# Depthwise convolution of a 31-tap layer shared between VectorE and a ScalarE and GpSimd pair, with three context units moved into norms

## The diff under test

Chunks 6 and 7 of the convolution leave VectorE. ScalarE multiplies each tap (an activation with the tap's weight as scale) into a place in the tile Y, or for tap 0, with the bias, into U; GpSimd adds the products to U, and also does the gating product of the two chunks. ScalarE's products stand between its copies of context units: taps 0 to 4 before the first copy, then four taps behind each copy. VectorE keeps chunks 0 to 5, with its partial sums in U in SBUF as before. The last three of the twelve context units leave this stage: one each is computed in n1 and n6 in place of keep_busy and around the wait for the factor's diagonal, and one behind the statistics of n3. The context tile UC is loaded back ahead of n6 rather than during the second feed-forward layer, and one of four tiles is no longer parked in DRAM.

```diff
-EARLY = 12
+EARLY = 9
+FILLS = ("fill_n1", "fill_n3", "fill_n6")
+POOL_CHUNKS = (6, 7)
...
+            def fill(n, first, end):
+                u, g = context_unit(n), SLAB_AT[FILLS[n - EARLY], 0]
+                w = slab(g).rearrange("p (k n) -> p k n", k=KT)
+                if first == 0:
+                    slab_loaded(pe, g)
+                    unit_half(pe, u - UNIT_BANKS, 2)
+                for i in range(first, end):
+                    j, k = i // KT, i % KT
+                    ins = nc.tensor.matmul(half_of(u, j), w[:, k, j * P:(j + 1) * P], UC[:, k, :],
+                                           start=(k == 0), stop=(k == KT - 1))
+                if end == 2 * KT:
+                    ins.then_inc(sem(f"unit{u % UNIT_BANKS}"), 1)
...
-                unit_half(pe, u - UNIT_BANKS, 2)
-                keep_busy(u, 2)
+                fill(n, 0, 4)
                 pe.wait_ge(sem(name + "_diag"), before(name + "_diag") + 1)
                 nc.tensor.matmul(banks[STAT][:, 0:T], ones, RS[:, 0:T], start=True, stop=True).then_inc(sem(name + "_wide"), 1)
+                fill(n, 4, 2 * KT)
...
             def channel_sum(c):
-                pe.wait_ge(sem("conv"), c + 1)
+                if c in POOL_CHUNKS:
+                    pe.wait_ge(sem("pool_steps"), 2 * TAPS - len(POOL_CHUNKS) + POOL_CHUNKS.index(c) + 1)
+                else:
+                    pe.wait_ge(sem("conv"), c + 1)
...
-            for n in range(7):
+            for n in range(6):
                 early(n)
             for c in range(4):
                 channel_sum(c)
-            for n in range(7, EARLY - 2):
+            for n in range(6, EARLY - 1):
                 early(n)
-            for c in range(4, 6):
-                channel_sum(c)
-            early(EARLY - 2)
             early(EARLY - 1, (0,))
-            for c in range(6, KT):
+            for c in range(4, KT):
                 ins = channel_sum(c)
...
-            part_spread("n1", FIRST_UNIT["ffn0_in"])
-            stage("ffn0_in", H, "n2_h", count=1, busy=3)
+            part_spread("n1", EARLY)
+            stage("ffn0_in", H, "n2_h", count=1)
...
-            stage("kv", H, "n4_h", count=1, busy=5)
+            fill(EARLY + 1, 0, 2 * KT)
+            stage("kv", H, "n4_h", count=1)
...
-            part_spread("n6", FIRST_UNIT["ffn1_in"])
-            stage("ffn1_in", H, "n7_h", count=1, busy=3)
+            pe.wait_ge(sem("parked_back"), 16)
+            part_spread("n6", EARLY + 2)
+            stage("ffn1_in", H, "n7_h", count=1)
...
+            def tap_products(first, end):
+                for k in range(first, end):
+                    for i, c in enumerate(POOL_CHUNKS):
+                        if k == 0:
+                            act.wait_ge(sem("pool_steps"), i + 1)
+                            to = U[:, c, :]
+                        else:
+                            if k > 4:
+                                act.wait_ge(sem("pool_steps"), 2 + 2 * (k - 5) + i + 1)
+                            to = tap_place(k, i)
+                        nc.scalar.activation(to, G[:, c, k:k + T], ACT.Identity, scale=par_col("cm_dw", k * 8 + c),
+                                             bias=par_col("cm_dw_b", c) if k == 0 else 0.0).then_inc(sem("tap_product"), 1)
+            tap_products(0, 5)
             for n in range(EARLY - 1):
                 early_out(n)
+                tap_products(5 + 4 * n, min(9 + 4 * n, TAPS))
...
+        @block.gpsimd
+        def _(pool):
+            me = Steps(pool, sem("pool_steps"))
+            pool.wait_ge(sem("glu"), 1)
+            for c in POOL_CHUNKS:
+                unit_half(pool, FIRST_UNIT["cm_in"] + c, 2)
+                me.do(nc.gpsimd.tensor_tensor(G[:, c, TAPS - 1:], G[:, c, TAPS - 1:], SG[:, c, :], ALU.mult))
+            for k in range(1, TAPS):
+                for i, c in enumerate(POOL_CHUNKS):
+                    pool.wait_ge(sem("tap_product"), 2 * k + i + 1)
+                    me.ended(me.n - 1)
+                    me.do(nc.gpsimd.tensor_tensor(U[:, c, :], U[:, c, :], tap_place(k, i), ALU.add))
...
-            conv(2, {4: [(glu, (4,)), (glu, (5,))], 14: [(glu, (6,))], 22: [(glu, (7,))]})
+            conv(2, {4: [(glu, (4,)), (glu, (5,))]})
             conv(4)
-            conv(6)
```

More of the change, by code:

```diff
@@ L62 @@
 SCHEDULE = [
-    ("cm_in", 8, 8), ("early", EARLY, EARLY), ("cm_out", 4, 4),
[2 rows of a table removed]
+    ("cm_in", 8, 8), ("early", EARLY, EARLY), ("cm_out", 4, 4), ("fill_n1", 1, 1),
[2 rows of a table added]
     ("ffn1_in", 22, 22), ("ffn1_out", 11, 0),
@@ L224, in build @@
         d_rt = nc.dram_tensor("rt_rows", (8, 512), F32).ap()
-        d_park = nc.dram_tensor("park", (4, P, SLAB), F32).ap()
+        d_park = nc.dram_tensor("park", (3, P, SLAB), F32).ap()
         ring = sb("ring", (RING + 3) * SLAB)
@@ L475, in build, with tap_place, context_unit @@
                 second.append((FIRST_UNIT[name] + i, dst))
+        def tap_place(k, i):
+            return Y[:, (2 * (k - 1) + i) % KT, :]
+        def context_unit(n):
+            return FIRST_UNIT["early"] + n if n < EARLY else FIRST_UNIT[FILLS[n - EARLY]]
         def early_to(n, j):
@@ L531, in park @@
             def park(b, src):
-                sp.dma_start(d_park[b], src.rearrange("p c t -> p (c t)") if b == 3 else src).then_inc(sem("parked"), 16)
+                sp.dma_start(d_park[b], src.rearrange("p c t -> p (c t)") if b == 2 else src).then_inc(sem("parked"), 16)
             for g in range(DENSE_SLABS):
@@ L555, in _ @@
                     sp.wait_ge(sem("nc_h"), before("nc_h") + KT)
-                    park(3, UC)
-                for b in range(3):
+                    park(2, UC)
+                for b in range(2):
                     if g == SLAB_AT["early", 0] + 4 * b + 4 + RING:
@@ L561, in _ @@
                         park(b, STAGED[b])
-                if g == SLAB_AT["ffn1_in", 1]:
+                if g == SLAB_AT["ffn1_in", 0]:
                     sp.wait_ge(sem("att_out"), HEADS)
-                    sp.wait_ge(sem("parked"), 4 * 16)
-                    sp.dma_start(UC, tiles(d_park[3], KT)).then_inc(sem("parked_back"), 16)
+                    sp.wait_ge(sem("parked"), 3 * 16)
+                    sp.dma_start(UC, tiles(d_park[2], KT)).then_inc(sem("parked_back"), 16)
+                if g == SLAB_AT["ffn1_in", 3]:
+                    sp.wait_ge(sem("parked_back"), 16)
                     sp.dma_start(DV[:, 0:2, :], tiles(d_park[1], 2)).then_inc(sem("parked_back"), 16)
-                    sp.dma_start(DK[:, :, 0:T], tiles(d_park[2], KT)).then_inc(sem("parked_back"), 16)
+                if g == SLAB_AT["ffn1_in", 6]:
+                    unit_half(sp, FIRST_UNIT["fill_n6"], 2)
+                    sp.dma_start(DK[:, :, 0:T], tiles(STAGED[2], KT)).then_inc(sem("parked_back"), 16)
                 if g == SLAB_AT["dk", 0]:
@@ L736, in presummed, with part_spread @@
                     .then_inc(sem(name + "_sum"), 1)
-            def part_spread(name, u):
+            def fill(n, first, end):
[10 more added lines that the diff above has]
+                    ins.then_inc(sem(f"unit{u % UNIT_BANKS}"), 1)
+            def part_spread(name, n):
                 pe.wait_ge(sem(name + "_part"), before(name + "_part") + KT - 3)
@@ L1438, in early_out @@
             def early_out(n):
-                u = FIRST_UNIT["early"] + n
+                u = context_unit(n)
                 unit_ready(act, u)
@@ L1509, in _ @@
             scaled("n2", "n1_x", lambda c: ("ffn_pre", c))
+            early_out(EARLY)
             root("n2", 1)
@@ L1519, in _ @@
                 nc.scalar.activation(tiles(SQ[:, c, :], 2), by_parity(X[:, c, :]), ACT.Square).then_inc(sem("n4_sq"), 1)
+            early_out(EARLY + 1)
             root("n4", 1)
@@ L1542, in _ @@
             scaled("n7", "n6_x", lambda c: ("ffn_pre", 8 + c))
+            early_out(EARLY + 2)
             root("n7", 1)
@@ L2425 @@
     }
-    weights["early"] = np.concatenate([weights["mv"], weights["dv"], weights["dk"]])
+    context = np.concatenate([weights["mv"], weights["dv"], weights["dk"]])
+    weights["early"] = context[:EARLY]
+    for i, name in enumerate(FILLS):
+        weights[name] = context[EARLY + i:EARLY + i + 1]
     for i in range(2):
```

## What the kernel has to compute

```
u = rms_norm(x, mix_pre_g)
a, g = split(u @ cm_w_in + cm_b_in)
v = a * sigmoid(g)                                    # 256 x 1024
v = depthwise_causal_conv(v, cm_dw[31]) + cm_dw_b     # each channel by itself
h = silu(layer_norm(v, cm_ln_g, cm_ln_b)) @ cm_w_out + cm_b_out
x = x + rms_norm(h, mix_post_g)
...
# second block, independent of x: projections of the context tokens
uc = modulate(rmsnorm(ctx), ...);  mv, dv, dk parts of uc @ w_in_2
```

## Where the time went without the edit

| what | value |
|---|---|
| median of 3 runs | 2335.01 us (2333.03 to 2336.78) |
| profiled execution: its time, its span | 2334.66 us, 2332.5 us |
| TensorE busy (whole span) | 2274.1 us, 97% |
| VectorE busy | 789.6 us, 34% |
| ScalarE busy | 405.6 us, 17% |
| GpSimd busy | 0.2 us, 4 instructions |
| 104 to 144 us (taps, context units): TensorE, VectorE, ScalarE busy | 40.00, 40.00, 3.24 us |
| 144 to 165 us: TensorE, VectorE busy, granted clock | 17.60, 14.87 us, 0.84 |
| 200 to 206 us (norm n1): TensorE, VectorE busy | 5.37, 5.20 us |

### Profiler output for the unedited kernel

One profiled execution on the slowest core, in us unless ns is written; L12 is line 12 of the kernel. 1 busy time (PEld: TensorE's weight loads), 2 busy tenths in 40 slices (PEclk: granted clock), 3 DMA queues, 4 the chain that ended last, 5 costly groups with the idle time before them and its releaser, 6 DMA issues.

```text
span 2332.5 us, 31481 instructions
## 1 busy us (share of the span) xinstructions
PE 2274.1 (97%) x12948; PEld 1719.3 (74%) x12948; DVE 789.6 (34%) x1923; ACT 405.6 (17%) x969; POOL 0.2 (0%) x4
## 2 busy tenths in 40 slices
PE   9999999999999999999999999999999999999998
PEld 7888888888888888888887895555555555555555
DVE  7974343323134432120646622222222122222212
ACT  3133210201014211020135211111111111111112
POOL 0000000000000000000000000000000000000000
PEclk9999999999999999999999999999999999999999
DMA  9643447467633444427521549999999999999997
GB/s 394 221 153 136 148 159 273 158 234 282 225 126 127 144 145 157 150 91 232 182 99 66 233 193 378 427 426 428 429 427 428 428 429 428 428 428 426 427 426 296
DMA packets 66118, 640.74 MB, mean 275 GB/s; under 512 B 7480, under 2 KB 9912, under 8 KB 12640
## 3 DMA queue, kind: packets, MB, share of 16 engines
q1 hardware_dynamic: 66016, 639.30, 69.2%
HBM read 631.91 MB, written 5.26 MB: 273 GB/s over the span
## 4 chain that ended last, share of the span: by engine, by line
PE 75%; DMA 15%; DVE 8%; issue 1%; ACT 0%; DVEq 0%; SPq 0%
PE bank L687 27%; PE bank L1253 14%; DMA arena<-in_experts 10%; PE bank L684 6%; PE bank L775 5%; DMA ring<-in_experts 4%; PE bank L1290 4%; DVE arena L1948 4%; PE bank L701 3%; PE bank L676 2%; PE bank L1244 2%; PE bank L1212 1%; PE bank L786 1%; PE bank L1200 1%; PE bank L1069 1%
## 5 line engine op out<-in xcount | busy, mean ns | idle before, releaser
L687 PE MATMUL bank<-arena,ring 128*128 128x256 f32 x3136 | 680.3, 379 | 0.0
L687 PEld LDWEIGHTS bank<-arena,ring 128*128 128x128 f32 x3136 | 595.4, 190 | 80.7
L2366 DVE TENSOR_SCALAR arena<-bank 128x256 f32<-128x256 f32 x64 | 27.2, 425 | 675.7 <-PE bank L1253 675.7
L1253 PE MATMUL bank<-arena 128*64 128x256 f32 x2048 | 231.5, 380 | 12.5 <-DMA arena<-in_experts 12.4
L1253 PE MATMUL bank<-ring,arena 128*64 128x256 f32 x2048 | 233.9, 383 | 6.0 <-DMA ring<-in_experts 6.0
L1253 PEld LDWEIGHTS bank<-ring,arena 128*64 128x64 f32 x2048 | 143.2, 137 | 111.7 <-issue 30.1
L1253 PEld LDWEIGHTS bank<-arena 128*64 128x64 f32 x2048 | 144.4, 137 | 101.3 <-DMA arena<-in_experts 20.8
L684 PE MATMUL bank<-ring,arena 128*128 128x256 f32 x608 | 132.0, 379 | 0.0
L684 PEld LDWEIGHTS bank<-ring,arena 128*128 128x128 f32 x608 | 115.4, 190 | 15.6
L775 PE MATMUL bank<-arena,ring 128*128 128x256 f32 x576 | 124.6, 379 | 0.0
L775 PEld LDWEIGHTS bank<-arena,ring 128*128 128x128 f32 x576 | 109.4, 190 | 14.9
(11 more groups left out here) (317 smaller groups left out, 1994.8 us busy)
## 6 DMA issues: line engine op xcount, KB each, us to landing
ring<-in_dense SPq DMA_DIRECT2D x203, 1024.0 KB, 4.9
arena<-in_experts SPq DMA_DIRECT2D x96, 2048.0 KB, 31.1
ring<-in_experts SPq DMA_DIRECT2D x87, 2048.0 KB, 30.9
ring<-in_experts SPq DMA_DIRECT2D x16, 1024.0 KB, 32.7
arena<-park SPq DMA_DIRECT2D x4, 1024.0 KB, 8.1
park<-ring SPq DMA_DIRECT2D x3, 1024.0 KB, 8.8
arena<-in_dense SPq DMA_DIRECT2D x2, 1024.0 KB, 19.1
ring<-arena SPq DMA_DIRECT2D x16, 128.0 KB, 5.8
```

The costliest lines, as they stand in the source:

```text
L687: ins = nc.tensor.matmul(o, w[:, k, j * P:(j + 1) * P], src[:, k, :], start=(k == 0), stop=(k == KT - 1))
L1253: ins = nc.tensor.matmul(o, XGT[:, k, e * CAP:(e + 1) * CAP], w[:, k, :], start=False, stop=(k == KT - 1), skip_group_check=True)
L2366: V.tensor_scalar(tiles(glu, 2), bank[:, :, 0, :], 7.0, None, ALU.min).then_inc(sem("up_read"), 1)
```

## Expected

VectorE's chain, taking turns at SBUF with GpSimd, was to bound the convolution: about 33 us back against 24 us off, plus 9 us, plus 7 us of norms, a little for TensorE's wait: 2351 us, range 2315 to 2364 us.

## Measured

The kernel now needs 0.51% more time.

The changed kernel took 2346.05 us (median of 5 runs, 2344.72 to 2347.9) against 2333.74 us before (median of 5): ratio 1.0051, 95% interval 1.0036 to 1.0066. It is 12.3 us slower. The prediction was 2351 us, with 0.56 on slower. The profiled execution took 2347.9 us and spans 2346.1 us, 13.6 us more than the one before.

What follows compares the result with a forecast made beforehand.

Steps and rivals of the forecast that it cites:

- 0.56 on slower: Whole kernel: the chance given to the changed kernel being slower was 0.56, against 0.37 for faster and 0.07 for the same.
- The work taken off VectorE and TensorE: Convolution stage: taps (about 24 us) and three context units (about 20.7 us) leave; unhindered, channel sums end about 24 us earlier.
- GpSimd's 62 operations: Convolution: two-input operations take turns at SBUF with VectorE's taps, putting 62 times 0.53, about 33 us, back on VectorE's chain.
- The moved units: Three norms: each takes one context unit that does not fully fit its wait, adding about 7 us together.
- A little for TensorE's longer wait: TensorE in the convolution stage: its longer wait would change the time by a little, minus or plus, with no size given.
- The other side: Convolution: engines do not hinder each other, GpSimd keeps up, 24 minus 7 us gained, 2318 us; chance 0.37, including partial hindrance.
- 9 plus 7 us: Whole kernel: 9 us from the convolution (about 33 us against 24 us taken off) plus 7 us of norms.
- the hold of one add: Convolution: each GpSimd operation delays VectorE by 0.53 us, a dependent VectorE add with its wait, GpSimd taken as no quicker.

## Review

### Why the prediction was right

The main cause: VectorE's taps read two tensors from SBUF, GpSimd's adds do too, and the two engines did such work only in turns. A tap beside an add took 0.87 us in place of 0.40 us. With VectorE's partial sums moved to PSUM, and the work otherwise the same, the kernel took 2316.05 us instead of 2346.05 us, and the taps 0.39 us beside the adds. In that run two gating products that read two SBUF tensors still took 1.60 us beside the adds, against 0.75 us without, while taps with one SBUF tensor to read and their result in SBUF lost nothing.

- *The work taken off VectorE and TensorE would end the stage 24 us earlier if nothing else were slowed.* Right. With the sums in PSUM the last eight channel sums end at 132.25 us (130.36 plus 1.89) instead of 154.76 us (152.79 plus 1.97), 22.5 us earlier, and TensorE does not wait for them.

- *GpSimd's 62 operations would each hold VectorE up by 0.53 us, 33 us in all, so that the stage ends 9 us later.* The mechanism was right, the size too large. 56 adds ran beside taps, and each cost VectorE 0.47 us (0.87 less 0.40), 26 us in all against the 24 us taken off. The other six operations cost VectorE little. One gating product ran early in 0.74 us, and the eight VectorE instructions beside it took 3.64 us instead of 3.26 us; the other hung behind VectorE for 14.06 us. Of the last four adds the first waited 13.9 us behind VectorE's last taps, and the rest ran when those were done.

- *Why the stage still ended 5.0 us later.* VectorE began its run of taps 0.9 us late, 0.4 us of it the eight instructions just named; for the rest no cause is shown. The run itself was 1.7 us longer (93.76 against 92.05 us). The four late adds put the last sum 2.35 us behind the sums of chunks 4 and 5 (157.78 against 155.43 us), and the prediction had not worked that out. With the units left in their old place all 60 adds ran in one train at 0.87 us, the run of taps was 3.7 us longer, it began 1.2 us late, and the last sums started at the same time (157.68 us): four more adds in turn cost the taps about what the late adds cost at the end.

- *The rule behind that hold.* The Trainium skill, "SBUF — State Buffer", section "Who interferes with whom", says that a VectorE instruction with two SBUF inputs contends with a GpSimd instruction that reads SBUF, and that one with at most one such input, outside the modes that use two ports, does not. The traces agree with both (0.87 us with the partial sum in SBUF, 0.39 us with it in PSUM).

- *It was the two engines' SBUF operands, not ScalarE's new products or the waits.* With GpSimd's adds cut to 16 columns, and ScalarE's products and the waits kept, 32 adds ran beside 37 taps between 80 and 95 us, and the taps took 0.40 us each.

- *The moved units would cost 2.7, 1.8 and 2.7 us in the norms.* Right: 2.64, 1.62 and 2.63 us, 6.9 us together. A unit takes 6.9 us, the wait in a norm was shorter than that, and what does not fit is added. In the convolution the units had cost nothing: left there beside the new convolution, the kernel took 2340.07 us, 6 us less than with them moved. Moved alone, with the convolution wholly on VectorE, they took the kernel to 2344.32 us against 2334.18 us.

- *A little for TensorE's longer wait.* Right and small, but by another way than the long wait suggests. TensorE stood still for 20.20 us in front of the sums of chunks 2 and 3, and its granted clock was 0.51 from 115 to 130 us, half speed (1.2 GHz); from 140 to 156 us it was back at 1.00 (2.4 GHz), and this wait cost time only by making ScalarE's last products, and with them the last four adds, late. Then TensorE idled 3.75 us in front of the sums of chunks 4 and 5, the granted clock was 0.51 from 156 to 166 us, and the layer norm's 8 matmuls of squares took 6.44 us, against 5.70 us before, where TensorE had idled 2.35 us in front of the last sums, and 3.72 us where it had not waited for them.

- *The other side, 2318 us, if the two engines did not hinder each other.* That is what the kernel with the sums in PSUM took: 2316.05 us. The arithmetic of that case was right; its condition, that the two engines do not hinder each other, did not hold for two SBUF operands.

The sum was 9 plus 7 us and came out as 5.0 plus 0.8 plus 6.9 plus 0.9 us in the profiled execution (13.6 us), 12.3 us between the medians. The term that was mis-sized is the hold of one add, 0.53 us taken from a dependent VectorE add with its wait, 0.47 us measured, and the number of adds that meet a tap, 56 and not 62. That the hold came so near is partly luck. The prediction took it to be as long as a GpSimd add, and that add takes not 0.53 but 0.69 us where nothing hinders it; VectorE lost only a part of this. A hold of the whole 0.69 us would have given 43 us (62 times 0.69), and not 33.

### What to carry to other kernels

Before work is given to GpSimd beside a busy VectorE, count the SBUF tensors that VectorE's instructions read there: with two, each add here cost VectorE 0.47 us, more than the tap of 0.40 us that it was to save, and with the partial sums in PSUM it cost nothing. Work is moved to a gap only as far as the gap goes: a unit of 6.9 us lengthened the norms by 1.6 to 2.6 us, so that only 4 to 5 us of it fitted into each. And when an engine is relieved, the other that ended level with it has to be relieved in the same run: units moved alone took 10 us more and gave nothing.

### What the runs showed of the hardware that was not expected

The turns are not always fair. A GpSimd operation that came while VectorE's taps ran one behind the other hung for 14.06 us and 13.9 us, while VectorE's taps stayed at 0.40 us; with the units left in their place one hung for 12.12 us, and with adds of 16 columns one for 24.1 us. Each ended when VectorE came to instructions with one SBUF tensor (79.97 us, in the two tensor_scalar at 79.42 us) or to the end of its taps (156.4 us). Once adds of 256 columns stood ready one behind another, the two engines changed places at every instruction for 48 us. Why a lone operation starves and a train alternates was not settled; no run here tells it apart, and among adds of 16 columns some kept pace with the taps and two hung.

A GpSimd add of 128x256 float32 took 0.69 us in a train where nothing hindered it, such an add or product 0.73 to 0.74 us alone, and an add of 128x16 took 0.22 us. The difference, 0.69 less 0.22, is as large as the 0.47 us that a tap lost beside the long add. That only this part of an add holds VectorE up is a guess that no run tests. VectorE's tap with the partial sum in PSUM was no slower than with it in SBUF (0.39 against 0.40 us).
